# Decay matrices built from stored running sums, and the chunk inverse started from VectorE's 32x32 block transposes

## The chip, the cores and the metric

The kernel runs on the 8 cores of one Trainium2 chip, each with its own part of the rows. The metric is the device time in microseconds (us) of the slowest core.

## The reference, cut to what matters

```
gc = jnp.cumsum(chunks(g), axis=-1)                        # running sums of log decays within a chunk
decay = jnp.exp(jnp.where(causal, gc[..., :, None] - gc[..., None, :], -jnp.inf))
kk = jnp.einsum('nbhid,nbhjd->nbhij', kc, kc)
tmat = jnp.eye(CHUNK) + jnp.where(strict, bc[..., :, None] * kk * decay, 0.0)
u = lax.linalg.triangular_solve(tmat, vc * bc[..., None], lower=True, unit_diagonal=True)
w = lax.linalg.triangular_solve(tmat, kc * (bc * jnp.exp(gc))[..., None], lower=True, unit_diagonal=True)
attn = jnp.where(causal, jnp.einsum('nbhid,nbhjd->nbhij', qc, kc) * decay, 0.0)
# then, chunk by chunk: v_new = u - w @ state;  o = ... ;  state = state * g_last + k_dec^T @ v_new
```

The kernel uses chunks of 128 rows, so each of the 8 heads has 8 chunks. It inverts the 128x128 triangular matrices: blocks of 16 rows by substitution, then three levels (16, 32, 64) that join neighbouring blocks with two matmuls each.

## The kernel before

After the conditioning and the other branch, the heads go through a pipeline of ten turns. In turn t, TensorE projects head t (40 units of three matmuls), the inverse of head t-1 is made, and the chunks of head t-2 are run in order. A turn has 23 slots: substitution steps in the first 15, X spread to full blocks in the next, then Y = X transposed, and two slots for each level. TensorE puts one projection unit, and where its time has come a step of the chunk chain, into every slot; after the slots come the key transposes, the products of the keys, and the rest of the units. Each engine runs its own list in order, so a wait in one slot holds all that stands behind it. The decay of a head is a mask times the log decays (GpSimd), a matmul with a triangular matrix (TensorE) and an exponential (ScalarE). GpSimd also masks the blocks that each level needs.

Of the kernel before, what the change touches and what calls it, by code (L numbers as in the profile page):

```python
# [5 lines left out]
P = 128  # L6
D = 1024
T = 1024
# [24 lines left out]
NCONST = LEVEL0 + NL  # L33
C_G, C_BETA, C_EG, C_ES, C_EGL, C_NB, C_HB = range(7)
# [46 lines left out]
def build_program(nc, a, out, y_dram):  # L81
    ctx = ExitStack()
    with ctx:
# [19 lines left out]
        raw_more = {}  # L103

# [182 lines left out]
        with ExitStack() as c1:  # L287
# [84 lines left out]
            NK = len(taps_at)  # L372
            dg_in = [sem(f"dg_in{n}") for n in range(NK)]
# [24 lines left out]
            with nc.Block() as block:  # L398
                @block.sync
                def _(sp):  # L400
# [45 lines left out]
                    for n in range(NY):  # L446
                        sp.wait_ge(y_stored[n], 16 * CT // NY)

                @block.scalar
                def _(act):  # L450
# [77 lines left out]
                    for i in range(CT):  # L528
# [71 lines left out]
                def _(pe):  # L600
# [146 lines left out]
                @block.vector  # L747
                def _(dve):
# [187 lines left out]
                    dve.wait_ge(col_dve, 3)  # L936
                    dve.tensor_copy(cols[:, :, C_G, :], g).then_inc(col_dve, 1)
                    dve.tensor_scalar(cols[:, :, C_BETA, :], cols[:, :, C_BETA, :], 1.0, 0.5, ALU.add, ALU.mult).then_inc(col_dve, 1)
                    dve.wait_ge(col_dve, 5)
                    dve.tensor_scalar(cols[:, :, C_HB, :], cols[:, :, C_BETA, :], 0.5, None, ALU.mult).then_inc(col_dve, 1)  # L940
                    dve.tensor_scalar(cols[:, :, C_NB, :], cols[:, :, C_BETA, :], -1.0, None, ALU.mult).then_inc(col_dve, 1)
                    dve.wait_ge(col_act, 5)
# [172 lines left out]
        with ExitStack() as c5:  # L1115
# [23 lines left out]
            sqj = s5("sqj", [P, P])  # L1139
            flat = lambda t: t[:, :, :].rearrange("p n d -> p (n d)")  # L1140
# [3 lines left out]
            X16, N16 = R[:, :, 0:SUB], R[:, :, 2 * SUB:3 * SUB]  # L1144
            attnT = qsq
# [3 lines left out]
            names = ("cw_in", "halo", "const", "rg_done", "mb_done", "c_dve", "c_pool", "ks_full", "rb_done", "ap_full", "xs_done", "st_full",  # L1149
                     "s_done", "kq_full", "at_done", "o1_done", "o2_full", "o_done", "dt_full", "dt_act", "dt_done",  # L1150
                     "qsq_done", "half_full", "n16_done", "sub_done", "so_done", "den_done", "ro_done", "on_done", "turned", "turned_hi", "turned_lo")
# [8 lines left out]
            x_done = [sem("x_done0"), sem("x_done1")]  # L1160
# [3 lines left out]
            ST_D, ST_NK, ST_KK, ST_M1, ST_X1, ST_X2, ST_NV = range(7)  # L1164

            def a_no(h, stage):


                if stage <= ST_KK:
                    return stage + (7 * h - 1 if h else 0)  # L1170
                return 3 + 7 * h + stage - ST_M1 + (3 if stage == ST_NV and h + 1 < HEADS else 0)
# [15 lines left out]
            bank4 = lambda b: ps[:, b, :].rearrange("p (n d) -> p n d", n=GT)  # L1187
            lev_r = lambda g: ps[:, LB + g, 0:GT * P // 2].rearrange("p (n d) -> p n d", n=GT)
# [14 lines left out]
            SLOT_LEVEL = SUB + 1  # L1203
            SLOTS = SLOT_LEVEL + 2 * (NL - 1)
# [66 lines left out]
            with nc.Block() as block:  # L1271
                @block.sync
                def _(sp):
                    sp.dma_start(cw[:, :, :], a["conv"]).then_inc(S["cw_in"], 16)
                    sp.dma_start(eye16[:, :], a["eye16"]).then_inc(S["cw_in"], 16)
                    sp.dma_start(nw[:, :], a["normw"]).then_inc(S["cw_in"], 16)
                    for t in range(TILE_DN + RW, TILE_OUT):
                        if t == TILES_LAST[0]:

                            sp.wait_ge(S["dt_full"], HEADS)  # L1280
# [16 lines left out]
                def _(pe):  # L1297
# [117 lines left out]
                    for t in range(TURNS):  # L1415
                        b, c = t - 1, t - 2
                        if t == 0:
                            decay(t)
                            own_decay(t)
# [6 lines left out]
                        for s in range(SLOTS):  # L1426
                            if b < HEADS:
                                if s == SUB:
                                    first_level(b)
                                elif s >= SLOT_LEVEL:  # L1430
# [4 lines left out]
                            if b < HEADS and s >= SLOT_LEVEL and (s - SLOT_LEVEL) % 2 and s < SLOTS - 1:  # L1435
                                level_x(b, (s - SLOT_LEVEL) // 2 + 1)
                            if t < HEADS and s == SLOTS - 3:
                                decay(t)
# [8 lines left out]
                        if t < HEADS:  # L1447
# [3 lines left out]
                            own_decay(t)  # L1451
# [9 lines left out]
                def _(act):  # L1461
# [34 lines left out]
                    def keys(h):  # L1496

                        for g in range(NQ):
# [6 lines left out]
                            if h:  # L1505
                                act.wait_ge(r_full[g], (NL - 1) * h)
                            for n in range(GT):
                                c = GT * g + n
                                sq = act.activation(mb[:, c, :], ps[:, AB + g, n * P:(n + 1) * P], ACT.Square, accum_out=ssk[:, h % 2, c:c + 1])
                            sq.then_inc(a_free[g], 1)  # L1510

                    def decay(h):
                        for g in range(NQ):
                            act.wait_ge(a_full[g], a_no(h, ST_D) + 1)
                            if h:
                                act.wait_ge(r_full[g], (NL - 1) * h)
                            act.activation(quad(N_, g), bank4(AB + g), ACT.Exp).then_inc(a_free[g], 1)

                    def own_decay(h):
                        act.wait_ge(S["dt_full"], h + 1)  # L1520
                        if h >= 2:
                            act.wait_ge(S["at_done"], h - 1)
                        act.activation(dec7[h % 2][:, :], ps[:, LB + 1, 0:P], ACT.Exp).then_inc(S["dt_act"], 1)
# [30 lines left out]
                    def level_r(h, l):  # L1554
                        for g in range(NQ):
                            act.wait_ge(r_full[g], (NL - 1) * h + l)
                            r = P if l < NM else LEVELS[l]
                            act.activation(quad(R, g)[0:r], lev_r(g)[0:r], ACT.Copy).then_inc(r_done[g], 1)

                    def level_x(h, l):  # L1560
                        for g in range(NQ):
                            act.wait_ge(a_full[g], a_no(h, ST_X1) + l)
                            act.activation(quad(X, g), bank4(AB + g), ACT.Copy).then_inc(a_free[g], 1)

                    act.wait_ge(S["cw_in"], 48)
                    for t in range(TURNS):
                        b, c = t - 1, t - 2
                        tile = tile_of_turn(t)
                        if t == 0:
                            decay(t)  # L1570
                            own_decay(t)
                            split_hi(act, tile + 2)
# [14 lines left out]
                        for s in range(SLOTS):  # L1587
                            l, second = (s - SLOT_LEVEL) // 2 + 1, (s - SLOT_LEVEL) % 2
                            if b < HEADS and s >= SLOT_LEVEL and not second:
# [3 lines left out]
                            if b < HEADS and s >= SLOT_LEVEL and second and l < NL - 1:  # L1593
                                level_x(b, l)
                            if t < HEADS and s == SLOTS - 3:
                                tanh(t, "k")
                            if t < HEADS and s == SLOTS - 1:
                                decay(t)
# [576 lines left out]
```

## Time and profile before

| | |
|---|---|
| time, median of 3 runs | 799.89 us (799.54 to 801.65) |
| the profiled execution: time, and span of its slowest core | 801.76 us, 800.0 us |
| spans of the eight cores | 777.6 to 800.0 us |
| busy over the span: PE, DVE, ACT, POOL | 677.3, 497.1, 314.6, 340.1 us |
| busy from 400 to 450 us: PE, DVE, ACT, POOL | 48.44, 34.63, 21.87, 20.23 us of 50, granted TensorE clock 1.00 |
| busy from 255 to 300 us (first turn): PE, DVE, ACT, POOL | 37.06, 14.98, 16.57, 15.23 us of 45, granted clock 0.92 |
| load of one 512 KB weight tile | 4.0 us from issue to landing (median of 67) |

PE is TensorE, DVE is VectorE, ACT is ScalarE, POOL is GpSimd, SP the engine that issues most transfers. From about 350 to 650 us the profile shows one turn after the other with TensorE busy nearly all the time.

### The profile page before, as it was taken

What the parts mean: (1) busy time and instruction counts of PE and PEld (TensorE: products, weight loads), DVE (VectorE), ACT (ScalarE), POOL (GpSimd) and SP (SyncE); (2) the same over time, 40 slices, a digit from 0 to 9 for tenths busy, and PEclk for the clock granted to TensorE, in tenths of its full rate; (3) what the DMA queues carried; (4) which work ended last, traced back from release to release, by engine and by line L of the source; (5) the groups of instructions that cost most, each with busy time, mean ns of one, the idle gap of its engine ahead of it and who ended that gap; (6) DMA issues with size and microseconds to landing.
All of it is one profiled execution on the core that took longest, in us unless ns stands there. A gap on an engine that the chain in (4) does not pass through costs nothing. (4 is left out here: it accounts for less than half of the span.)

```text
span 800.0 us, 10481 instructions; the slowest of 8 cores (777.6 to 800.0 us)
## 1 busy us (share of the span) xinstructions
PE 677.3 (85%) x3704; PEld 538.8 (67%) x3704; DVE 497.1 (62%) x1255; ACT 314.6 (39%) x668; POOL 340.1 (43%) x218
## 2 busy tenths in 40 slices
PE   2867997199769788999999999999999998795954
PEld 2434997065645566977878878878788787584743
DVE  2266899996133158276657766677667664648544
ACT  3454505021432243252443534535345344543632
POOL 0053589152131348234264162450724326965552
PEclk9888887578779999699999999999999999899978
DMA  8746000014094213001001010000100101555260
GB/s 259 250 148 197 27 0 1 0 31 109 13 292 181 86 52 106 27 1 53 28 30 51 1 54 27 27 29 25 54 27 1 54 27 54 177 165 184 79 263 27
DMA packets 21524, 64.39 MB, mean 80 GB/s; under 512 B 7200, under 2 KB 7968, under 8 KB 20192
## 3 DMA queue, kind: packets, MB, share of 16 engines
q1 hardware_dynamic: 19888, 59.51, 22.5%
q10 hardware_dynamic: 1584, 4.21, 1.6%
q8 instruction: 30, 0.49, 0.3%
q14 instruction: 22, 0.18, 0.1%
HBM read 61.74 MB, written 0.79 MB: 78 GB/s over the span
## 5 line engine op out<-in xcount | busy, mean ns | idle before, releaser
L134 POOL TENSOR_TENSOR wL<-raw,wH 128x1024 fp32r<-128x1024 f32 x59 | 143.9, 2445 | 186.3 <-ACT wH L130 186.1
L139 PE MATMUL ps<-hH,wH 128*128 128x512 f32 (+1 forms) x320 | 130.9, 409 | 0.7 <-POOL wL L134 0.7
L1666 POOL TENSOR_TENSOR mb<-Nm,cst 128x512 f32<-128x512 f32 x48 | 67.7, 1431 | 140.4 <-DVE Nm L1789 139.6
L141 PE MATMUL ps<-hH,wL 128*128 128x512 f32 (+1 forms) x320 | 119.2, 372 | 0.0
L140 PE MATMUL ps<-hL,wH 128*128 128x512 f32 (+1 forms) x320 | 118.9, 371 | 0.0
L130 ACT ACTIVATE wH<-raw 128x1024 fp32r<-128x1024 f32 x67 | 70.4, 1057 | 51.7 <-PE ps L141 26.4
L139 PE MATMUL ps<-wH,hH 128*128 128x512 f32 x152 | 71.7, 472 | 18.7 <-POOL wL L134 14.0
L141 PEld LDWEIGHTS ps<-hH,wL 128*128 128x128 f32 x320 | 61.2, 191 | 10.9
L139 PEld LDWEIGHTS ps<-hH,wH 128*128 128x128 f32 x320 | 61.5, 192 | 8.2 <-POOL wL L134 1.1
L140 PE MATMUL ps<-wL,hH 128*128 128x512 f32 x152 | 65.6, 432 | 0.0
L140 PEld LDWEIGHTS ps<-hL,wH 128*128 128x128 f32 x320 | 61.7, 193 | 5.7
L141 PE MATMUL ps<-wH,hL 128*128 128x512 f32 x152 | 65.4, 430 | 0.0
L1550 ACT ACTIVATE xs<-ps,cols 128x128 f32<-128x128 f32 x56 | 20.5, 367 | 101.0 <-PE ps L1403 100.8
L139 PEld LDWEIGHTS ps<-wH,hH 128*128 128x128 f32 x152 | 39.1, 257 | 26.5 <-POOL wL L134 15.5
L1756 DVE SCALAR_TENSOR_TENSOR kc<-cin_k,cw,kc 128x1024 f32<-128x1024 f32 x24 | 36.6, 1526 | 18.4 <-ACT kc L1485 18.1
L1367 PE MATMUL ps<-R,X 128*128 128x64 f32 (+1 forms) x384 | 42.5, 266 | 0.0
L141 PEld LDWEIGHTS ps<-wH,hL 128*128 128x128 f32 x152 | 39.0, 257 | 4.6
L1367 PEld LDWEIGHTS ps<-R,X 128*128 128x128 f32 (+1 forms) x384 | 40.7, 183 | 0.9
L140 PEld LDWEIGHTS ps<-wL,hH 128*128 128x128 f32 x152 | 39.4, 259 | 1.8
L1829 DVE TENSOR_TENSOR Y<-Y,ps 128x256 f32<-128x256 f32 (+1 forms) x48 | 20.1, 419 | 32.7 <-PE ps L1367 32.2
L617 PE MATMUL ps<-wada,p 128*128 128x512 f32 x64 | 34.0, 687 | 5.9 <-DMA wada<-in_wada_dram 5.9
L1354 PE MATMUL ps<-Y,mb 128*128 128x64 f32 x256 | 33.5, 281 | 2.6 <-issue 2.5
(392 smaller groups left out, 1418.7 us busy)
## 6 DMA issues: line engine op xcount, KB each, us to landing
raw<-in_w_dram SPq DMA_DIRECT2D x67, 512.0 KB, 4.0
wada<-in_wada_dram SPq DMA_DIRECT2D x8, 1024.0 KB, 6.7
wada<-in_wada_dram SPq DMA_DIRECT2D x2, 2048.0 KB, 17.8
xr<-in_x_dram ACTq DMA_DIRECT2D x5, 512.0 KB, 8.2
xr<-in_x_dram SPq DMA_DIRECT2D x3, 512.0 KB, 8.3
kc<-in_w_dram SPq DMA_DIRECT2D x2, 512.0 KB, 4.9
cst<-in_cst_dram SPq DMA_DIRECT2D x1, 640.0 KB, 10.4
s5b<-in_s5b_dram SPq DMA_DIRECT2D x1, 512.0 KB, 9.9
```

Source lines behind the costliest of these rows:

```text
L130: act.activation(wH[:, t % RS, :], raw_of(t), ACT.Copy).then_inc(w_hi, 1)
L134: ins = eng.tensor_tensor(wL[:, t % RS, :], raw_of(t), wH[:, t % RS, :].bitcast(F32), ALU.subtract)
L139: pe.matmul(dst, lh, rh, start=first, stop=False)
L140: pe.matmul(dst, lh, rl, start=False, stop=False)
L141: return pe.matmul(dst, ll, rh, start=False, stop=last)
L617: mm = pe.matmul(ps[:, 4 + f % 2, :], cB[:, r * KT // 2 + k, :], wada[:, u % RA, k, :], start=(r == 0 and k == 0), stop=(r == 1 and k == K ...
L1354: mm = pe.matmul(lev_r(g)[:, n, :], mb[:, c, :], odd(Y[h % 2], c, c + 1, b)[:, 0, :, :], start=True, stop=True)
L1367: mm = pe.matmul(lev_y(g)[0:r, n, :], X[0:r, GT * g + n, 0:r], R[0:r, GT * g + n, :], start=True, stop=True)
L1550: act.activation(xs[:, :], AP, ACT.Copy, scale=col(h, C_ES, n)).then_inc(S["xs_done"], 1)
L1666: tt(quad(mb, g), quad(N_, g), cst[:, LEVEL0 + l:LEVEL0 + l + 1, :].to_broadcast([P, GT, P]), ALU.mult).then_inc(S["mb_done"], 1)
L1756: dve.scalar_tensor_tensor(acc[:, :], cin[s][:, o + tap:o + tap + w], cw[:, h, SOFF[s] + tap:SOFF[s] + tap + 1], acc[:, :], ALU.mult, ALU. ...
L1829: tt(yv, yv, lev_y(g).rearrange("p n (q b) -> p (n q) b", b=LEVELS[l])[0:r], ALU.add).then_inc(y_done[g], 1)
```

## The change

The running sums come out of one more small matmul ahead of the heads, are stored to memory (64 rows of 128), and one transfer for each head brings the head's 1,024 sums back, the same on all 128 partitions. ScalarE subtracts the row's own sum from them (Relu with a bias, one chunk in each of slots 4 to 11) and takes the exponential in slots 12 and 13; the decay matmuls and GpSimd's product are gone. The first Y is X transposed in 32x32 blocks by VectorE. Level 16 multiplies by the unmasked matrix, and VectorE masks the result as it moves it out. For level 32, ScalarE packs the 64 columns that are needed, and VectorE transposes the two 32x32 blocks of X; level 64's X is transposed by TensorE at 64x64. GpSimd masks nothing any more.

```diff
...
                             act.activation(ex3.rearrange("p a b -> p (a b)"), ps[:, 3, 0:3 * HEADS * NT], ACT.Exp).then_inc(col_act, 1)
+                            act.activation(g_rows, ps[0:W, 3, 3 * W:3 * W + P], ACT.Copy).then_inc(col_act, 1)
+                            act.wait_ge(col_act, 6)
+                            act.dma_start(g_dram, g_rows).then_inc(g_stored, 16)
 
...
-                            pe.matmul(ps[:, 3, 2 * W:3 * W], cst[:, ONES, :], gg, start=True, stop=True).then_inc(col_pe, 1)
+                            pe.matmul(ps[:, 3, 2 * W:3 * W], cst[:, ONES, :], gg, start=True, stop=True)
+                            pe.matmul(ps[0:W, 3, 3 * W:3 * W + P], gg, cst[:, LE, :], start=True, stop=True).then_inc(col_pe, 1)
...
+                    g_cols = ps[:, 3, 0:W].rearrange("p (h n) -> p h n", n=NT)
+                    dve.tensor_scalar(cols[:, :, C_NG, :], g_cols, -1.0, None, ALU.mult).then_inc(col_dve, 1)
...
+            N32 = flat(mb)[:, 0:NT * 32].rearrange("p (n i) -> p n i", n=NT)
+            even = flat(mb)[:, NT * 32:NT * 96].rearrange("p (n i) -> p n i", n=NT)
...
+            DECAY_SLOT = 4
             SLOTS = SLOT_LEVEL + 2 * (NL - 1)
...
+                    def load_decay(h):
+                        if h:
+                            for g in range(NQ):
+                                sp.wait_ge(a_free[g], a_no(h - 1, ST_KK) + 1)
+                        sp.dma_start(flat(rg), g_dram[h * NT:(h + 1) * NT, :].rearrange("n t -> (n t)").unsqueeze(0).to_broadcast([P, T])).then_inc(S["rg_in"], 16)
+                    load_decay(0)
                     for t in range(TILE_DN + RW, TILE_OUT):
+                        for h in range(1, HEADS):
+                            if t == tile_of_turn(h + 1) + 2:
+                                load_decay(h)
...
-                    def decay(h):
-                        pe.wait_ge(S["rg_done"], h + 1)
-                        for g in range(NQ):
-                            bank = fill_a(h, ST_D, g)
-                            pe.matmul(bank, cst[:, LE, :], quad(rg, g).rearrange("p n d -> p (n d)"), start=True, stop=True).then_inc(a_full[g], 1)
-
-                    def own_decay(h):
-
-                        if h:
-                            pe.wait_ge(y_done[1], (NL - 1) * h)
-                        pe.matmul(ps[:, LB + 1, 0:P], rg[:, NT - 1, :], cst[:, LE, :], start=True, stop=True).then_inc(S["dt_full"], 1)
...
-                    def first_level(h):
-                        for g in range(NQ):
-                            pe.wait_ge(x_done[g], h + 1)
-                            transposes(h, ST_M1, g, lambda n: X[:, n, :])
...
                         b = LEVELS[l]
                         for g in range(NQ):
-                            if l < NM:
-                                pe.wait_ge(S["mb_done"], NQ * NM * h + NQ * l + g + 1)
                             if l == 1:
-                                pe.wait_ge(a_free[g], a_no(h, ST_M1) + 1)
-
-                                pe.wait_ge(S["dt_act"], h + 1)
+                                pe.wait_ge(y_first[g], h + 1)
                             else:
                                 pe.wait_ge(y_done[g], (NL - 1) * h + l - 1)
+                            if l == 2:
+                                pe.wait_ge(S["even_done"], h + 1)
                             for n in range(GT):
                                 c = GT * g + n
-                                if l < NM:
-                                    mm = pe.matmul(lev_r(g)[:, n, :], mb[:, c, :], odd(Y[h % 2], c, c + 1, b)[:, 0, :, :], start=True, stop=True)
+                                if l == 1:
+                                    mm = pe.matmul(lev_r(g)[:, n, :], N_[:, c, :], odd(Y[h % 2], c, c + 1, b)[:, 0, :, :], start=True, stop=True)
+                                elif l == 2:
+                                    mm = pe.matmul(lev_r(g)[0:PS, n, :], even[:, c, :], odd(Y[h % 2], c, c + 1, b)[:, 0, :, :], start=True, stop=True)
                                 else:
                                     mm = pe.matmul(lev_r(g)[0:b, n, :], N_[b:P, c, 0:b], Y[h % 2][b:P, c, b:P], start=True, stop=True)
                             mm.then_inc(r_full[g], 1)
...
                     def level_y(h, l):
                         for g in range(NQ):
                             pe.wait_ge(r_done[g], (NL - 1) * h + l)
-                            if l >= 2:
-
-                                pe.wait_ge(a_free[g], a_no(h, ST_X1) + l - 1)
-                            r = P if l < NM else LEVELS[l]
+                            if l == 2:
+                                pe.wait_ge(x_done[g], 2 * h + 2)
+                            elif l == 3:
+                                pe.wait_ge(a_free[g], a_no(h, ST_X2) + 1)
+                            r = rows_of(l)
                             for n in range(GT):
                                 mm = pe.matmul(lev_y(g)[0:r, n, :], X[0:r, GT * g + n, 0:r], R[0:r, GT * g + n, :], start=True, stop=True)
                             mm.then_inc(y_lev[g], 1)
 
-                    def level_x(h, l):
+                    def last_x(h):
                         for g in range(NQ):
-                            pe.wait_ge(y_done[g], (NL - 1) * h + l)
-                            transposes(h, ST_X1 + l - 1, g, lambda n: Y[h % 2][:, n, :])
+                            pe.wait_ge(y_done[g], (NL - 1) * h + 2)
+                            bank = fill_a(h, ST_X2, g)
+                            for n in range(GT):
+                                tr = pe.transpose(bank[0:PS, n * PS:(n + 1) * PS], Y[h % 2][0:PS, GT * g + n, 0:PS], ident[0:PS, 0:PS])
+                            tr.then_inc(a_full[g], 1)
...
-                    def decay(h):
-                        for g in range(NQ):
-                            act.wait_ge(a_full[g], a_no(h, ST_D) + 1)
-                            if h:
-                                act.wait_ge(r_full[g], (NL - 1) * h)
-                            act.activation(quad(N_, g), bank4(AB + g), ACT.Exp).then_inc(a_free[g], 1)
+                    def decay_offset(h, n):
+
+                        if n == 0:
+                            act.wait_ge(S["rg_in"], 16 * (h + 1))
+                        elif n == LAST:
+                            act.wait_ge(S["dt_done"], 2 * h + 1)
+                        act.activation(rg[:, n, :], rg[:, n, :], ACT.Relu, bias=col(h, C_NG, n)).then_inc(S["rg_done"], 1)
+
+                    def decay(h, g):
+                        act.wait_ge(S["rg_done"], (NT + NQ) * h + NT + g)
+                        act.activation(quad(rg, g), quad(rg, g), ACT.Exp, scale=-1.0).then_inc(S["rg_done"], 1)
...
-                    def level_x(h, l):
+                            act.activation(quad(R, g)[0:PS], lev_r(g)[0:PS], ACT.Copy).then_inc(r_done[g], 1)
+
+                    def even_columns(h):
                         for g in range(NQ):
-                            act.wait_ge(a_full[g], a_no(h, ST_X1) + l)
-                            act.activation(quad(X, g), bank4(AB + g), ACT.Copy).then_inc(a_free[g], 1)
+                            act.wait_ge(a_free[g], a_no(h, ST_KK) + 1)
+                            if h:
+                                act.wait_ge(r_full[g], (NL - 1) * (h - 1) + 2)
+                        act.activation(even[:, :, :].rearrange("p n (q b) -> p n q b", b=32), N_[:, :, :].rearrange("p n (q two b) -> p n q two b", two=2, b=32)[:, :, :, 0, :],
+                                       ACT.Copy).then_inc(S["even_done"], 1)
+
+                    def last_x(h):
+                        for g in range(NQ):
+                            act.wait_ge(a_full[g], a_no(h, ST_X2) + 1)
+                            act.activation(quad(X, g)[0:PS, :, 0:PS], ps[0:PS, AB + g, 0:GT * PS].rearrange("p (n d) -> p n d", n=GT),
+                                           ACT.Copy).then_inc(a_free[g], 1)
...
-                            if b < HEADS and s >= SLOT_LEVEL and not second:
+                            if b < HEADS and s > SLOT_LEVEL and not second:
                                 level_r(b, l)
                             if c >= 0 and (s + 1) % 3 == 1:
                                 scaled(c, (s + 1) // 3)
-                            if b < HEADS and s >= SLOT_LEVEL and second and l < NL - 1:
-                                level_x(b, l)
+                            if b < HEADS and s == 7:
+                                even_columns(b)
+                            if b < HEADS and s == SLOT_LEVEL + 3:
+                                last_x(b)
+                            if t < HEADS and DECAY_SLOT <= s < DECAY_SLOT + NT:
+                                decay_offset(t, s - DECAY_SLOT)
+                            elif t < HEADS and s in (DECAY_SLOT + NT, DECAY_SLOT + NT + 1):
+                                decay(t, s - DECAY_SLOT - NT)
                             if t < HEADS and s == SLOTS - 3:
                                 tanh(t, "k")
-                            if t < HEADS and s == SLOTS - 1:
-                                decay(t)
                             if t < HEADS:
...
-                            if b < HEADS and s == SUB:
-                                act.wait_ge(a_full[1], a_no(b, ST_M1) + 1)
-                                if b >= 2:
-                                    act.wait_ge(S["ap_full"], NT * (b - 1))
-                                act.activation(quad(Y[b % 2], 1), bank4(AB + 1), ACT.Copy).then_inc(a_free[1], 1)
...
-                    def log_decay(h):
+                    def own_offset(h):
+                        pool.wait_ge(S["rg_in"], 16 * (h + 1))
                         if h:
-                            for g in range(NQ):
-                                pool.wait_ge(a_full[g], a_no(h - 1, ST_D) + 1)
-                            pool.wait_ge(S["dt_full"], h)
-                        tt(rg[:, :, :], cst[:, GT_:GT_ + 1, :].to_broadcast([P, NT, P]),
-                           cols[:, h, C_G, :].unsqueeze(2).to_broadcast([P, NT, P]), ALU.mult).then_inc(S["rg_done"], 1)
-
-                    def level(h, l):
-                        for g in range(NQ):
-                            if l == 0:
-                                pool.wait_ge(a_free[g], a_no(h, ST_KK) + 1)
-                                if h:
-                                    pool.wait_ge(r_full[g], (NL - 1) * h)
-                            elif l == 1:
-                                pool.wait_ge(S["n16_done"], NQ * h + g + 1)
-                            else:
-                                pool.wait_ge(r_full[g], (NL - 1) * h + l - 1)
-                            tt(quad(mb, g), quad(N_, g), cst[:, LEVEL0 + l:LEVEL0 + l + 1, :].to_broadcast([P, GT, P]), ALU.mult).then_inc(S["mb_done"], 1)
+                            pool.wait_ge(S["dt_act"], h)
+                        pool.tensor_scalar(og[:, :], rg[:, LAST, :], col(h, C_NG, LAST), 0.0, ALU.add, ALU.min).then_inc(S["dt_done"], 1)
...
                 @block.vector
...
                         dve.wait_ge(S["c_dve"], 3 * h + 3)
                         dve.wait_ge(a_full[g], a_no(h, ST_KK) + 1)
+                        dve.wait_ge(S["rg_done"], (NT + NQ) * h + NT + g + 1)
+                        if h:
+                            dve.wait_ge(r_full[g], (NL - 1) * h)
                         for n in range(GT):
                             c = GT * g + n
-                            ins = dve.scalar_tensor_tensor(N_[:, c, :], N_[:, c, :], csc[:, h % 2, C3, c:c + 1], ps[:, AB + g, n * P:(n + 1) * P],
+                            ins = dve.scalar_tensor_tensor(N_[:, c, :], rg[:, c, :], csc[:, h % 2, C3, c:c + 1], ps[:, AB + g, n * P:(n + 1) * P],
                                                            ALU.mult, ALU.mult)
                         ins.then_inc(a_free[g], 1)
...
-                    def blocks_system(h, g):
-
-                        dve.wait_ge(S["mb_done"], NQ * NM * h + g + 1)
-                        dve.tensor_reduce(quad(N16, g), quad(mb, g).rearrange("p n (q i) -> p n i q", i=SUB), AX, ALU.add).then_inc(S["n16_done"], 1)
+                    def blocks_system(h):
+
+                        for k in range(P // 32):
+                            rows = slice(32 * k, 32 * k + 32)
+                            if k == 0:
+                                for g in range(NQ):
+                                    dve.wait_ge(a_free[g], a_no(h, ST_KK) + 1)
+                            tt(N32[rows, :, :], N_[rows, :, rows], cst[rows, LEVEL0:LEVEL0 + 1, rows].to_broadcast([32, NT, 32]),
+                               ALU.mult).then_inc(S["n16_done"], 1)
+                        dve.wait_ge(S["n16_done"], 5 * h + 4)
+                        tt(N16[:, :, :], N32[:, :, 0:SUB], N32[:, :, SUB:2 * SUB], ALU.add).then_inc(S["n16_done"], 1)
...
+                    def first_y(h, g):
+
+                        dve.wait_ge(x_done[g], 2 * h + 1)
+                        if h >= 2:
+                            dve.wait_ge(S["ap_full"], NT * (h - 1))
+                        dve.transpose(quad(Y[h % 2], g).rearrange("p n d -> p (n d)"), quad(X, g).rearrange("p n d -> p (n d)")).then_inc(y_first[g], 1)
+
+                    def first_r(h):
+
+                        for g in range(NQ):
+                            dve.wait_ge(r_full[g], (NL - 1) * h + 1)
+                            pairs = cst[:, PAIR16:PAIR16 + 1, 0:PS].to_broadcast([P, GT, PS])
+                            tt(quad(R, g), lev_r(g), pairs, ALU.mult).then_inc(r_done[g], 1)
+
+                    def second_x(h):
+
+                        for g in range(NQ):
+                            dve.wait_ge(y_done[g], (NL - 1) * h + 1)
+                            for k in range(2):
+                                ins = dve.transpose(diag32(X, g, k, 32 * k), diag32(Y[h % 2], g, 2 * k, 64 * k))
+                            ins.then_inc(x_done[g], 1)
+
                     def level_y(h, l):
                         for g in range(NQ):
                             dve.wait_ge(y_lev[g], (NL - 1) * h + l)
-                            dve.wait_ge(a_free[g], a_no(h, ST_M1) + 1)
-                            if l > 1:
-                                dve.wait_ge(y_done[g], (NL - 1) * h + l - 1)
-                            r = P if l < NM else LEVELS[l]
-                            yv = quad(Y[h % 2], g).rearrange("p n (q two b) -> p (n q) two b", two=2, b=LEVELS[l])[0:r, :, 1, :]
-                            tt(yv, yv, lev_y(g).rearrange("p n (q b) -> p (n q) b", b=LEVELS[l])[0:r], ALU.add).then_inc(y_done[g], 1)
+                            Yh, new = Y[h % 2], lev_y(g)
+                            if l == 1:
+                                yv = quad(Yh, g).rearrange("p n (q two b) -> p (n q) two b", two=2, b=SUB)[:, :, 1, :]
+                                ins = tt(yv, yv, new.rearrange("p n (q b) -> p (n q) b", b=SUB), ALU.add)
+                            elif l == 2:
+                                for k in range(2):
+                                    ins = dve.tensor_copy(diag32(Yh, g, 2 * k, 64 * k + 32), new[32 * k:32 * k + 32, :, 32 * k:32 * k + 32])
+                            else:
+                                ins = dve.tensor_copy(quad(Yh, g)[0:PS, :, PS:P], new[0:PS])
+                            ins.then_inc(y_done[g], 1)
...
```

## Rows read from the trace of the kernel before

**Rows 1.** Timeline (start us, us, engine, line): first turn, then one turn's levels.

```profile
264.94 3.68 PE L1319 MATMUL ps<-rg,cst 128*128 128x512 f32 x4 [4.35 <-POOL rg L1653]
...
437.54 1.04 PE L1307 MATMUL ps<-cst,Y 128*128 128x128 f32 x8
...
440.76 1.90 PE L1367 MATMUL ps<-R,X 128*128 128x64 f32 x16
...
444.93 1.96 PE L1319 MATMUL ps<-rg,cst 128*128 128x512 f32 x4 [0.34 <-ACT X L1563]
445.21 2.60 DVE L1756 SCALAR_TENSOR_TENSOR vc<-cin_v,cw,vc 128x1024 f32<-128x1024 f32 x2
...
448.64 1.14 PE L1367 MATMUL ps<-R,X 64*64 64x64 f32 x16
```

**Rows 2.** Timeline of GpSimd and of ScalarE at the start of the next turn's slots.

```profile
468.07 2.39 POOL L134 TENSOR_TENSOR wL<-raw,wH 128x1024 fp32r<-128x1024 f32 x1 [2.62 <-ACT wH L130]
...
473.49 0.37 ACT L1550 ACTIVATE xs<-ps,cols 128x128 f32<-128x128 f32 x1 [2.44 <-PE ps L1403]
```

More of the change, by code:

```diff
@@ L32 @@
 IDENT, LE, GT_, ONES, JSWAP, BLOCKS, LEVEL0 = range(7)
-NCONST = LEVEL0 + NL
-C_G, C_BETA, C_EG, C_ES, C_EGL, C_NB, C_HB = range(7)
+PAIR16 = LEVEL0 + 1
+NCONST = LEVEL0 + 2
+C_NG, C_BETA, C_EG, C_ES, C_EGL, C_NB, C_HB = range(7)
 NCOL = 7
@@ L78, with build_program @@
 AX = mybir.AxisListType.X
-def build_program(nc, a, out, y_dram):
+def build_program(nc, a, out, y_dram, g_dram):
     ctx = ExitStack()
@@ L103, in build_program @@
         raw_more = {}
+        g_stored = sem("g_stored")
         def raw_of(t):
@@ L372, in build_program @@
             NK = len(taps_at)
+            g_rows = ksb[0:W, 0, :]
             dg_in = [sem(f"dg_in{n}") for n in range(NK)]
@@ L447, in _ @@
                         sp.wait_ge(y_stored[n], 16 * CT // NY)
+                    sp.wait_ge(g_stored, 16)
                 @block.scalar
@@ L1159, in build_program @@
             y_lev, y_done = [sem("y_lev0"), sem("y_lev1")], [sem("y_done0"), sem("y_done1")]
-            x_done = [sem("x_done0"), sem("x_done1")]
+            x_done, y_first = [sem("x_done0"), sem("x_done1")], [sem("y_first0"), sem("y_first1")]
             AB, LB, SB, CB = 2, 4, 6, 7
-            ST_D, ST_NK, ST_KK, ST_M1, ST_X1, ST_X2, ST_NV = range(7)
+            ST_NK, ST_KK, ST_X2, ST_NV = range(4)
             def a_no(h, stage):
                 if stage <= ST_KK:
-                    return stage + (7 * h - 1 if h else 0)
-                return 3 + 7 * h + stage - ST_M1 + (3 if stage == ST_NV and h + 1 < HEADS else 0)
+                    return stage + (4 * h - 1 if h else 0)
+                return 2 + 4 * h + stage - ST_X2 + (2 if stage == ST_NV and h + 1 < HEADS else 0)
             fills = []
@@ L1434, in _ @@
                                 chain(c, s + 1)
[L1435 to L1438, printed above, removed]
+                            if b < HEADS and s == SLOT_LEVEL + 3:
+                                last_x(b)
                             if t == TURNS - 1 and s in (6, 7):
@@ L1569, in _ @@
                         if t == 0:
-                            decay(t)
+                            split_hi(act, tile + 2)
+                            for n in range(NT):
+                                decay_offset(t, n)
+                            for g in range(NQ):
+                                decay(t, g)
                             own_decay(t)
-                            split_hi(act, tile + 2)
                             evict(t, "k", 0)
@@ L1592, in _ @@
                                 scaled(c, (s + 1) // 3)
-                            if b < HEADS and s >= SLOT_LEVEL and second and l < NL - 1:
-                                level_x(b, l)
+                            if b < HEADS and s == 7:
+                                even_columns(b)
+                            if b < HEADS and s == SLOT_LEVEL + 3:
+                                last_x(b)
+                            if t < HEADS and DECAY_SLOT <= s < DECAY_SLOT + NT:
+                                decay_offset(t, s - DECAY_SLOT)
+                            elif t < HEADS and s in (DECAY_SLOT + NT, DECAY_SLOT + NT + 1):
+                                decay(t, s - DECAY_SLOT - NT)
                             if t < HEADS and s == SLOTS - 3:
                                 tanh(t, "k")
-                            if t < HEADS and s == SLOTS - 1:
-                                decay(t)
                             if t < HEADS:
@@ L1701, in _ @@
                             scalings(t)
-                            level(t, 0)
                             for n in blocks_of_turn(t):
@@ L1706, in _ @@
                         elif t < HEADS:
-                            level(b, 1)
-                            log_decay(t)
+                            own_offset(t)
                             split_lo(pool, tile + 2)
-                            for l in range(2, NM):
-                                level(b, l)
-                            level(t, 0)
                             scalings(t)
@@ L1720, in _ @@
                             u = 0
-                            if b < HEADS:
-                                level(b, 1)
-                            else:
+                            if b >= HEADS:
                                 while u < 2:
@@ L1734, in _ @@
                                     u += 1
-                                if b < HEADS:
-                                    if slot == SUB - 1:
-                                        level(b, 2)
-                                    elif slot == SLOT_LEVEL + 3:
-                                        query_squares(b)
+                                if b < HEADS and slot == SLOT_LEVEL + 3:
+                                    query_squares(b)
                 @block.vector
@@ L1819, in spread @@
                            blocks, ALU.mult).then_inc(x_done[g], 1)
+                    def first_y(h, g):
[4 more added lines that the diff above has]
+                    def first_r(h):
+                        for g in range(NQ):
+                            dve.wait_ge(r_full[g], (NL - 1) * h + 1)
+                            pairs = cst[:, PAIR16:PAIR16 + 1, 0:PS].to_broadcast([P, GT, PS])
+                            tt(quad(R, g), lev_r(g), pairs, ALU.mult).then_inc(r_done[g], 1)
+                    def second_x(h):
+                        for g in range(NQ):
+                            dve.wait_ge(y_done[g], (NL - 1) * h + 1)
+                            for k in range(2):
+                                ins = dve.transpose(diag32(X, g, k, 32 * k), diag32(Y[h % 2], g, 2 * k, 64 * k))
+                            ins.then_inc(x_done[g], 1)
                     def level_y(h, l):
@@ L1891, in _ @@
                                 system(t, g)
-                            for g in range(NQ):
-                                blocks_system(t, g)
+                            blocks_system(t)
                             continue
@@ L1905, in _ @@
                                 elif s == SUB:
-                                    dve.wait_ge(a_full[0], a_no(b, ST_M1) + 1)
-                                    if b >= 2:
-                                        dve.wait_ge(S["ap_full"], NT * (b - 1))
-                                    dve.tensor_copy(quad(Y[b % 2], 0), bank4(AB)).then_inc(a_free[0], 1)
+                                    for g in range(NQ):
+                                        first_y(b, g)
+                                elif s == SLOT_LEVEL:
+                                    first_r(b)
                                 elif second:
                                     level_y(b, l)
+                                    if l == 1:
+                                        second_x(b)
                             if t == TURNS - 1:
@@ L1940, in _ @@
                             silu(b, "v")
-                            for g in range(NQ):
-                                blocks_system(t, g)
+                            blocks_system(t)
                         if t == HEADS:
@@ L2125, in _layout @@
     cst += [same, same & (p_ > f_)]
-    cst += [(p_ // (2 * b) == f_ // (2 * b)) & (p_ % (2 * b) >= b) & (f_ % (2 * b) < b) for b in LEVELS[1:]]
+    cst += [(p_ // (2 * SUB) == f_ // SUB) & (p_ % (2 * SUB) < SUB)]
     b_ada = f('b_ada')[0]
```

46 lines of the change are left out of this document (22 added, 24 removed).

## Prediction

> Where the change acts, TensorE sets the pace: in the middle turns it is busy 48 of every 50 us at the full clock, and VectorE has about 15 us to spare.
>
> TensorE loses work in each turn [rows 1]: the decay matmuls with the wait ahead of them (1.96 + 0.34 us), two groups of eight transposes (1.04 us each), half of a third, and at level 32 the step from sixteen 128x64 products (1.90 us) to the 64x64 form (1.14 us). With the last chunk's own decay that is about 6 us a turn. Not all of it comes back. VectorE now does the transposes and one masking, some 2.5 us more in each turn, just in the level slots, where it also has convolution passes of 1.30 us each (2.60 for two) between the levels; those stood just in time for TensorE before. I expect the levels to become bound by VectorE, and 3.5 to 4 us of the 6 to remain.
>
> A new wait takes part of that again. The transfer of the sums stands in the queue behind a weight load that is released by GpSimd's split, which ends at 470.46 [rows 2]. With 4.0 us or more to land, behind another load, the sums come at 475 to 477. ScalarE stands in slot 4 waiting for them from about 471, and the chain's next scaling, at 473.49 [rows 2], stands behind it: some 2.5 to 4 us lost in each of the six turns that carry a chain.
>
> Sum: six turns at about -1.5 us, the turn without a chain -4, the last inverse -2.5, and -4 in the first turn, where TensorE need not wait for GpSimd's product and the decay matmuls (4.35 + 3.68 us) [rows 1]: about -20 us.
>
> The strongest way to the other side: the sums land later, ScalarE stands 6 us or more in each turn, and what the levels give is more than lost: 804 us.
>
> I predict 780 us, range 762 to 796; faster by over 0.3% 0.85, within 0.3% 0.06, slower by over 0.3% 0.09.

## The result, and the profile after

The change made the kernel slower. It takes 814.68 us (median of 4 runs, 814.21 to 818.08) against 800.77 us before (4 runs, one more than in the table above, 799.54 to 808.91); the ratio is 1.0161, with a 95% interval from 1.0088 to 1.0234.

The page of the kernel after, its slowest core: busy time of each engine, and the granted clock of TensorE in 40 slices of the span (PEclk, in tenths of full speed).

```profile
span 812.4 us, 10137 instructions; the slowest of 8 cores (796.1 to 812.4 us)
## 1 busy us (share of the span) xinstructions
PE 681.0 (84%) x3530; PEld 544.4 (67%) x3530; DVE 525.0 (65%) x1351; ACT 315.9 (39%) x701; POOL 265.5 (33%) x170
...
PEclk9877887577789999798897997988979859978978
```

The same line of the page before:

```profile
PEclk9888887578779999699999999999999999899978
```

TensorE has fewer matmuls (3,530 against 3,704) and GpSimd is busy 75 us less, and yet TensorE is busy longer, on the slowest core of each: 681.0 us against 677.3. The line PEclk points to the reason: from about 350 to 650 us, where it stood at 9 before, it goes up and down between 7 and 9.

From here on, rows are of core 3, whose profile of before was shown too. This is the table of stretches of the kernel after (us, TensorE's busy time and instructions, granted clock, share of the transfer engines, GB/s) over one turn, cut at the level slots:

```profile
464.39:489.00 24.61, 21.23 (x116) 0.93 0.12 44
489.00:494.00 5.00, 4.69 (x52) 1.00 0.33 105
494.00:498.00 4.00, 3.72 (x30) 0.64 0.00 0
498.00:502.00 4.00, 4.00 (x26) 0.50 0.00 0
502.00:506.00 4.00, 4.00 (x18) 0.58 0.02 4
506.00:519.65 13.65, 13.65 (x75) 1.00 0.12 38
```

And the same stretch of a turn in the kernel before:

```profile
466.37:482.00 15.63, 14.78 (x77) 1.00 0.20 69
482.00:486.00 4.00, 3.66 (x30) 1.00 0.00 0
...
490.00:494.00 4.00, 4.00 (x39) 1.00 0.02 4
494.00:498.00 4.00, 3.66 (x24) 1.00 0.00 0
498.00:502.00 4.00, 4.00 (x45) 1.00 0.00 0
502.00:518.00 16.00, 16.00 (x92) 1.00 0.00 1
```

After, the clock falls to 0.50, that is to 1.2 of its 2.4 GHz, in the later level slots and comes back some 10 us later. At half for the whole of 498 to 502, and for the part that 0.64 and 0.58 give of the stretches beside it (2.9 and 3.4 of 4 us), it makes 10.2 us. Such a stretch of 10.2 us is in each of the first five turns on all eight cores (a turn is measured below). Before, the clock was at 1.00 from 350 to 650 us on all eight cores.

The timeline of TensorE in these slots of the kernel after (start us, us, engine, line, operation, count, idle before and what ended it):

```profile
485.36 2.00 PE L1360 MATMUL ps<-Y,Nm 128*128 128x64 f32 x16 [0.39 <-DVE Y L1834]
...
492.07 1.14 PE L1376 MATMUL ps<-R,X 64*64 64x64 f32 x16
...
494.28 0.49 PE L1397 MATMUL ps<-state_,kc 128*128 128x128 f32 x2 [0.59 <-DVE state_ L1884]
...
495.14 1.06 PE L1384 MATMUL ps<-cst,Y 64*64 64x64 f32 x8
496.13 1.96 PE L1364 MATMUL ps<-Y,Nm 64*64 64x64 f32 x16
...
499.39 1.97 PE L1376 MATMUL ps<-R,X 64*64 64x64 f32 x16
```

The first turn, in the timeline of TensorE, begins at once:

```profile
262.06 0.47 PE L141 MATMUL ps<-hH,wH 128*128 128x512 f32 x1 [2.28 <-PEq L979]
```

These rows answer to those of [rows 1]. The decay matmuls (1.96 us) and two groups of eight transposes (1.04 us each) are gone, and level 32 is down from 1.90 to 1.14 us. But the sixteen 64x64 products of level 64, which took 1.14 us before, take 1.97 us now; the eight small transposes ahead of them take 1.06 us. The waits for VectorE that stand in front are short: 0.39 and 0.59 us.

What became of [rows 2] is the other thing: timeline of GpSimd, of the issuing engine, of ScalarE and of TensorE at the start of the same turn.

```profile
466.11 2.39 POOL L136 TENSOR_TENSOR wL<-raw,wH 128x1024 fp32r<-128x1024 f32 x1 [5.49 <-ACT wH L132]
```
```profile
468.95 0.38 SPq L1296 DMA_DIRECT2D rg<-g_scratch  x1
```
```profile
468.72 0.37 ACT L1562 ACTIVATE xs<-ps,cols 128x128 f32<-128x128 f32 x1 [2.14 <-PE ps L1415]
473.14 0.70 ACT L1525 ACTIVATE rg<-rg,cols 128x128 f32<-128x128 f32 x2 [4.05 <-DMA rg<-g_scratch]
```
```profile
474.14 0.49 PE L1419 MATMUL ps<-xs,kn 128*128 128x128 f32 x2 [1.95 <-ACT xs L1562]
```

GpSimd's split ends at 468.50, the transfer of the sums is issued at 468.95 and needs 4.2 us. ScalarE stands 4.05 us for it, the chain's next scaling, which stands behind it, comes late, and TensorE is idle for 1.95 us.

Turns can be measured from the first chunk product of a head (vb with Y in the timeline) to that of the next. The first five of these took 51.59 to 51.70 us on every core before, and 53.6 to 55.5 us after, 51.63 and 54.60 on average. The loss lies in the turns: from the first chunk product of the first head to that of the last it took 364.4 us before and 382.0 us after (median of the cores), 17.6 us more, while what comes ahead of it became 4.0 us shorter and what comes behind it stayed within 0.3 us.

### The profile page after: what moved, and what is told of

The parts are those of the page before. It is cut to its first block and busy times, and to the rows that moved or that the text cites. A ratio compares the mean times of both kernels' runs of the same rounds, so it can differ in the third digit from the quotient of the medians.

```text
span 812.4 us, 10137 instructions; the slowest of 8 cores (796.1 to 812.4 us)
## 1 busy us (share of the span) xinstructions
PE 681.0 (84%) x3530; PEld 544.4 (67%) x3530; DVE 525.0 (65%) x1351; ACT 315.9 (39%) x701; POOL 265.5 (33%) x170
## 5 line engine op out<-in xcount | busy, mean ns | idle before, releaser
L141 PE MATMUL ps<-hH,wH 128*128 128x512 f32 (+1 forms) x320 | 138.3, 432 | 3.1 <-PEq L979 2.3
L142 PE MATMUL ps<-hL,wH 128*128 128x512 f32 (+1 forms) x320 | 124.8, 390 | 0.0
L143 PE MATMUL ps<-hH,wL 128*128 128x512 f32 (+1 forms) x320 | 124.5, 389 | 0.0
L141 PEld LDWEIGHTS ps<-hH,wH 128*128 128x128 f32 x320 | 66.3, 207 | 13.4 <-issue 3.5
L142 PEld LDWEIGHTS ps<-hL,wH 128*128 128x128 f32 x320 | 66.7, 208 | 6.0
L1682 POOL TENSOR_TENSOR csc<-csc,mh 128x8 f32<-128x8 f32 x8 | 13.3, 1664 | 138.7 <-DVE csc L1775 138.7
L1376 PE MATMUL ps<-R,X 64*64 64x64 f32 (+1 forms) x384 | 42.7, 280 | 0.0
L1419 PE MATMUL ps<-xs,kn 128*128 128x128 f32 x112 | 25.7, 313 | 20.1 <-ACT xs L1562 20.1
L1376 PEld LDWEIGHTS ps<-R,X 64*64 64x64 f32 (+1 forms) x384 | 39.9, 193 | 2.7 <-issue 1.8
L1419 PEld LDWEIGHTS ps<-xs,kn 128*128 128x128 f32 x112 | 18.5, 199 | 32.0 <-ACT xs L1562 30.9
```

Source lines behind the costliest of these rows:

```text
L141: pe.matmul(dst, lh, rh, start=first, stop=False)
L142: pe.matmul(dst, lh, rl, start=False, stop=False)
L143: return pe.matmul(dst, ll, rh, start=False, stop=last)
L1376: mm = pe.matmul(lev_y(g)[0:r, n, :], X[0:r, GT * g + n, 0:r], R[0:r, GT * g + n, :], start=True, stop=True)
L1419: pe.matmul(ST, kn[h % 2][:, n, :], xs[:, :], start=True, stop=True).then_inc(S["st_full"], 1)
L1682: tt(c(RK), c(SSE), mh[:, :], ALU.pow).then_inc(S["c_pool"], 1)
```

## The experiments

The first four ran beside a kernel before that took 796.12 us (median), the last two beside one of 800.21 us; so what is compared are the ratios to the kernel before, and the turns (the first five of every core). None of the added matmuls is read by anything.

### The transfer of the sums, issued one load earlier

```diff
-                            if t == tile_of_turn(h + 1) + 2:
+                            if t == tile_of_turn(h + 1) + 1:
                                 load_decay(h)
```

> The transfer of the next head's sums is issued one weight load earlier, so that it no longer waits for GpSimd's last split of the turn; nothing else changes. In the changed kernel a turn takes about 54.7 us (51.6 before): TensorE stands for ScalarE's wait on the sums (1.75 us in one place), its granted clock is at half for 10.2 us in the level slots of every turn, and in every second turn for 3.4 us more after the wait. Theory A (the level slots hold too little TensorE work since the decay matmuls and the wide transposes are gone, and the clock falls there by itself): the wait and the 3.4 us go, the 10.2 us at half clock stay in every turn; about 52 us a turn, about 798 us in all. Rival B (the wait on the sums is what brings the clock down, also later in the turn): the clock stays at full through the middle turns; about 46.8 us a turn, about 767 us.

Measured: 790.91 us, ratio 0.9928 (0.9897 to 0.9959); turns of 51.60 us (median; 51.8 on average). In the turn that is shown next, the transfer for the following turn is issued at 444.70, right behind a weight load at 444.27 and ahead of that turn's chain, and ScalarE no longer waits for it. The table of stretches of one turn of this kernel:

```profile
396.37:418.00 21.63, 20.20 (x122) 1.00 0.08 29
418.00:422.00 4.00, 3.98 (x45) 1.00 0.37 131
422.00:426.00 4.00, 3.43 (x31) 0.76 0.01 4
426.00:430.00 4.00, 4.00 (x25) 0.50 0.00 0
430.00:434.00 4.00, 4.00 (x18) 0.50 0.00 0
434.00:448.02 14.02, 14.02 (x75) 0.99 0.20 74
```

The clock is at 1.00 from the start of the turn through the chain, and still falls in the level slots, for 10.2 us in this turn and in 33 of the 40. So the wait on the sums isn't what brings it down there; rival B falls. The wait has a price of its own: 54.6 - 51.8 = 2.8 us a turn on average. Of that, 2.0 us are idle time (4.0 us in the turn from 464.39 above, 55.26 - 51.29; 2.0 us here, 51.65 - 49.63), and the rest fits the 3.4 us at half clock, worth up to 1.7 us, that stood behind the wait in 21 of the 40 turns and are gone here.

### Four matmuls added in the level slots, the late transfer kept

```diff
+                            if b < HEADS and SLOT_LEVEL <= s < SLOT_LEVEL + 4:
+                                pe.matmul(fill_a(b, ST_X2, s % 2), cst[:, LE, :], cst[:, 0:4, :].rearrange("p a b -> p (a b)"), start=True, stop=True)
                             if b < HEADS and s == SLOT_LEVEL + 3:
                                 last_x(b)
```

> The changed kernel with four matmuls of 512 columns added in the level slots of each turn (constants times constants into a free bank, never read), some 0.9 us each at full clock; the late transfer of the sums stays. Theory A (too little TensorE work in the level slots lets the clock fall): the granted clock stays at full in the level slots, which gives back up to 5.1 us a turn, against 3.6 us of added work of which some falls into TensorE's waits: about 53 us a turn and about 805 us, thus faster than 814.7 although work was added. Rival B (the wait on the sums brings the clock down): the half clock stays, the added work costs its time, 3.6 us or more in each of eight turns: 843 us or more.

Measured: 798.16 us, ratio 1.0012 (0.9977 to 1.0047); turns of 53.8 us (median). With work added and nothing taken away, the kernel got faster than the changed one (1.0161). The level slots of one turn, in the table of stretches:

```profile
372.00:376.00 4.00, 4.00 (x33) 1.00 0.00 0
376.00:380.00 4.00, 4.00 (x49) 1.00 0.00 0
380.00:384.00 4.00, 3.78 (x25) 1.00 0.02 4
384.00:388.00 4.00, 4.00 (x27) 1.00 0.00 0
```

The 10.2 us at half clock are gone in the middle turns. What is left on cores 0 and 3 are stretches of 3.4 us in some turns, and the wait.

### Both

The two edits above together.

> Both: the early transfer and the four added matmuls. Theory A: full clock through the middle turns and no wait on the sums, about 50 us a turn, about 789 us, faster than the early transfer alone (798). Rival B: the early transfer alone already keeps the clock, and the added work then costs up to 3.6 us a turn on top of 767: about 790 us, slower than the early transfer alone by some 20 us.

Measured: 777.74 us, ratio 0.9776 (0.9726 to 0.9825); turns of 50.05 us (median), 1.6 us shorter than with the early transfer alone although some 3.6 us of work were added. Theory A holds again, and rival B's order is turned round.

### Two units in each level slot

```diff
-                return slot + 1 if t < HEADS else ...
+                return slot + 1 + max(0, slot - SUB) if t < HEADS else ...
...
-                            units(pe, t, u, u + 5)
+                            units(pe, t, u, u + 3)
                             gram(t)
-                            units(pe, t, u + 5, u + 9)
+                            units(pe, t, u + 3, u + 9)
```

with the early transfer.

> The early transfer, and two projection units instead of one in each of the six level slots, so that five of the value projection's units (three matmuls of 512 columns each) stand in the level slots instead of behind them; no work is added. Theory A: the level slots hold enough TensorE work, the clock stays at full, and the removed work shows: about 47 us a turn, about 770 us. Rival C (VectorE's passes in the level slots hold TensorE, with the clock only following from the waits): the units moved ahead change little, the waits for VectorE stay; about 52 us a turn and 795 us as with the early transfer alone under theory A.

Measured: 788.99 to 808.28 us in five runs, too wide a scatter for a ratio, and neither the 770 us of theory A nor the picture of rival C. In the profiled execution (803.07 us) 30 of the 40 turns took 48.4 to 50.7 us, with 3.4 us or nothing at half clock; with no work added and none left out, 48.4 us is 3.2 us less than a turn of the kernel before. But in the other 10 turns, on six of the cores, the clock stood at half for 27.3 us, from behind the first level's products to beyond the last level slot, and these turns took 60.7 to 62.7 us. Two rows of TensorE in such a turn, on core 7:

```profile
466.51 1.97 PE L1376 MATMUL ps<-R,X 64*64 64x64 f32 x16
...
478.07 1.97 PE L1376 MATMUL ps<-R,X 64*64 64x64 f32 x16
```

Theory A, taken as "the more work in the level slots, the better the clock holds", fails in these turns. Why the clock falls in some of them and not in others is not shown. The units that came forward into the first of these slots are narrow ones of 132 columns.

### The kernel before, its decay matmuls moved out of the level slots

```diff
-                            if t < HEADS and s == SLOTS - 3:
-                                decay(t)
...
                         if t < HEADS:
+                            decay(t)
                             keys(t)
```

> The kernel before, with one thing moved: the decay matmuls of the next head (1.96 us of TensorE's work a turn) stand right behind the level slots, ahead of the key transposes, instead of in the fourth level slot. The same work, the same result. Theory A1 (the decay matmuls of 512 columns are what kept the clock up in the level slots): the granted clock now falls there in every turn, as in the changed kernel, about 10 us at half, turns of about 56 us, about 825 us against 796. Rival A2 (the wide transposes are as much of what is missing, and three groups of eight are still here): the clock stays at full, turns of 51.6 us as before, about 796 us.

Measured: 802.58 us, ratio 1.0032 (0.9996 to 1.0068); turns of 51.91 us against 51.63. The clock stays at 1.00 from 350 to 650 us. So the decay matmuls alone were not what held the clock up in the kernel before: with the transposes and the wider level 32 still in the level slots, it doesn't fall without them. Theory A1 falls in this form.

### Two matmuls put back at the place of the decay matmuls

```diff
                             if b < HEADS and s == SLOT_LEVEL + 3:
+                                for g in range(NQ):
+                                    pe.matmul(fill_a(b, ST_X2, g), cst[:, LE, :], cst[:, 0:4, :].rearrange("p a b -> p (a b)"), start=True, stop=True)
                                 last_x(b)
```

with the early transfer.

> The changed kernel with the early transfer, and with two matmuls of 512 columns (constants, never read) in the fourth level slot, where the decay matmuls stood before: their work is put back there, and nothing else. With the early transfer alone a turn took 51.6 us, 10.2 of them at half clock. Theory A1: the clock stays at full, which gives back about 5 us a turn against 1.9 us of added work: about 49 us a turn, about 773 us. Rival A2: the clock still falls in most turns, about 53 us a turn, about 800 us.

Measured: 776.68 us, ratio 0.9708 (0.9633 to 0.9782); turns of 48.69 us (median; 49.5 on average). In 24 of the 40 turns the clock does not fall; 14 turns of 50.4 us keep a stretch of 3.4 us at half clock in the level slots, and two on cores 4 and 7 a longer one (17.1 us in a turn of 55.8 us). The timeline of TensorE in the level slots, with the same products as in the rows of the kernel after above:

```profile
416.69 0.49 PE L1397 MATMUL ps<-state_,kc 128*128 128x128 f32 x2 [0.58 <-DVE state_ L1886]
...
417.46 1.88 PE L1445 MATMUL ps<-cst 128*128 128x512 f32 x4
419.27 0.63 PE L1384 MATMUL ps<-cst,Y 64*64 64x64 f32 x8
419.84 1.14 PE L1364 MATMUL ps<-Y,Nm 64*64 64x64 f32 x16
...
421.66 1.14 PE L1376 MATMUL ps<-R,X 64*64 64x64 f32 x16
```

The added work costs 1.88 us, and all that follows it runs at full clock: 0.63, 1.14 and 1.14 us where it was 1.06, 1.96 and 1.97. The waits for VectorE are the same as without the two matmuls (0.58 us here). Were they what bound the slots, or by themselves what let the clock fall, the added work could not have made the turn 2.9 us shorter.

Shown, then, is that the clock falls in the level slots of the changed kernel whether the wait on the sums is there or not, and that 1.9 us of wide products in them keeps it up in most turns. Not shown is which of the removed pieces matters: moving the decay matmuls away alone did not let the clock fall, and the transposes were not taken out alone. Nor was the clock tested without the short waits for VectorE.

## Why the prediction was wrong

The main cause of the slower time is TensorE's clock. In a turn one head is projected, the triangular matrices of the head before are inverted, and the chunks of the one before that are run; the last six of a turn's slots, the level slots, join the blocks of the inverse. With the decay matmuls and most of the wide transposes gone, the level slots hold short waits and mostly narrow products (64 to 132 columns), and there the granted clock fell from 2.4 to 1.2 GHz for 10.2 us of every turn; before the change it had been at full on all cores from 350 to 650 us. What was removed (about 6 us of a turn) was paid back by the products that stayed: the sixteen 64x64 products took 1.97 us instead of 1.14. What shows it is work added for nothing. Four unread matmuls of 512 columns in these slots made the changed kernel faster, from a ratio of 1.0161 to the kernel before to 1.0012. With the transfer of the running sums issued earlier, two of them (1.88 us) shortened a turn from 51.60 to 48.69 us (medians), and the ratio went from 0.9928 to 0.9708.

A second cause of about the same size is the wait of ScalarE for the transfer that brings a head's running sums back. With that transfer issued one weight load earlier and nothing else changed, a turn went from 54.6 to 51.8 us on average and the ratio from 1.0161 to 0.9928. Either of the two taken away leaves no clear loss; both together bring a gain of 2 to 3% (ratios of 0.9776 with four added matmuls and 0.9708 with two).

Point by point:

- "TensorE sets the pace", and loses "about 6 us a turn" in decay matmuls, transposes and level 32: right in the records. The pieces are gone or as small as forecast, wherever the clock is at full.
- "I expect the levels to become bound by VectorE, and 3.5 to 4 us of the 6 to remain": this is the step that failed. It put the loss in the level slots down to VectorE, 2 to 2.5 us of it, but VectorE held TensorE up for only 0.39 and 0.59 us there. The forecast took every product that stayed at its duration of before, thus at the full clock, and never asked what the thinner slots would do to the clock. Half clock for 10.2 us costs up to 5.1 us a turn, which is more than the 3.5 to 4 us that were to remain. Where the clock held, the gain was there: with two added matmuls and the early transfer 51.63 - 48.69 = 2.9 us remained in most turns after paying for 1.88 us of added work, and with the early transfer and two projection units instead of one in each level slot, no work added, the turns at full clock took 48.4 to 49.0 us, 2.6 to 3.2 us less than before. So the forecast of the gain was near the mark for the clock that it assumed.
- The wait on the sums, "some 2.5 to 4 us lost in each of the six turns that carry a chain": right in mechanism. GpSimd's split, which releases the weight load ahead of the transfer, ends at 468.50, the transfer is issued at 468.95, ScalarE stands 4.05 us, and moving the transfer gave back 2.8 us a turn. That this lies in the range is partly luck: 2.0 us were idle time, less than forecast; the rest fits a half clock of 3.4 us behind the wait in about every second turn, which the forecast did not have.
- 4 us from the first turn and 4 us from the turn without a chain: about half of it. TensorE did start the first projection without waiting for GpSimd (262.06, where it began the decay matmuls at 264.94 before), but the first chunk product of the first head came at 348.5 us instead of 352.6 (median of the cores), 4 us earlier, where 8 were forecast for the two turns. The cores of one execution differ by up to 22 us in that time, so this is a rough reading.
- 2.5 us from the last inverse: none of it. The turn that holds it took 53.9 us before and after (median of the cores).
- Turns with a chain: forecast -1.5 us each, measured +3.0 (51.6 to 54.6 on average); the difference of 4.5 us is within the 5.1 us that the half clock can cost. The -1.5 was also the best end of the forecast's own terms: 3.5 to 4 us gained and 2.5 to 4 us lost give anything from -1.5 to +0.5, in the middle -0.5, and with that the sum would have been about 786 us instead of 780.
- The way to the other side that was named, later sums and 6 us of waiting a turn, is not what happened: ScalarE stood 4.05 us, and the turn lost 2.8 us by it.

The Trainium skill ("TensorE: Matmul & The Clock Gate", section "HAM oscillation — how this bites in real kernels") tells of a kernel with thin matmuls whose clock falls and rises again in every round, there because of waits for transfers. The trace agrees that it comes in every round (10.2 us of every turn). It does not agree on the waits: in the kernel with the early transfer no transfer held TensorE ahead of the fall, and its longest idle time in these slots was 0.59 us. The section "A second HAM failure mode: psum-queue depth-cycling" of the same page of the Trainium skill has short idle times between groups of matmuls as the cause of such changes of level. Here the same short idle times (0.58 us) stayed with two matmuls added, and in most turns the clock did not fall there. So neither rule alone would have given the time.

Which of the removed pieces the clock needed stays open. The kernel before, with its decay matmuls moved just behind the level slots, kept the full clock (51.91 us a turn), so they alone did not hold it. Nor is more work in these slots always enough: with two projection units instead of one in each level slot, 10 of 40 turns (the first five of every core) had the clock at half for 27.3 us from the first levels on, and the kernel took 788.99 to 808.28 us. The rule by which the clock falls is not shown here; that it falls there, and what it costs, is.

## What to carry to other kernels

When a change takes work off TensorE, look at what is left around it and at the granted clock of that stretch: the products that stay may run at half speed, and the busy share doesn't show it (3.7 to 4.0 of every 4 us, before and after). A cheap test is to put unread wide products back and see whether the time falls. And when a transfer is put into a queue, see which earlier entry of that queue releases it: one place earlier was worth 2.8 us a turn here, for one changed digit.

## What the runs showed of the hardware

- The clock that is granted fell with TensorE busy: from 489 to 494 us it was busy 4.69 of 5 us at full clock, and in the next stretch the clock was going down. Idle time of 1.95 us in one piece at the start of a turn, among matmuls of 512 columns, was followed by 3.4 us at half clock; pieces of 1.97 and 2.05 us in other turns of the same core were not.
- Ahead of the heads, between some 56 and 219 us, the granted clock stood at 0.81 for most of the time on all eight cores of the profiled execution after, and on six of that before; with two matmuls added it did so on none. The turns that are compared lie behind it.
- A transfer of the same 4 KB to all 128 partitions (512 KB landed) took 4.0 to 4.7 us from issue to landing on the slowest core after (median of eight 4.3), little more than a weight load of 512 KB there (median 3.9 us).
- VectorE's passes in the level slots of the changed kernel, in its timeline:

```profile
484.60 1.30 DVE L1834 STREAM_TRANSPOSE Y<-X 128x512 f32<-128x512 f32 x2
...
490.07 1.25 DVE L1848 STREAM_TRANSPOSE X<-Y 32x128 f32<-32x128 f32 x4
```

  The transposes in 32x32 blocks took 0.65 us for 128x512 floats (1.30 for two), and 0.31 us for 32x128 (1.25 for four), so a quarter of the columns on a quarter of the partitions still cost about half the time. Four small transposes cost nearly as much as two full ones.
